# Gate biases added inside the projection matmuls and norm parameters spread by TensorE in PSUM, in place of broadcast loads; two buffers for h

### What does this kernel compute?

```python
def layer_norm(x, g, b):
    mu = jnp.mean(x, axis=-1, keepdims=True)
    xc = x - mu
    var = jnp.mean(xc * xc, axis=-1, keepdims=True)
    return xc * lax.rsqrt(var + LN_EPS) * g + b

def hybrid_layer(...):
    proj = x @ w_in                      # 512 x 1024 @ 1024 x 4352; the last 2048 columns are gate_logits
    ...
    gates = jax.nn.sigmoid(gate_logits + b_gate).reshape(B, S, 2, D)
    merged = gates[:, :, 0, :] * (ya @ w_proj_a) + gates[:, :, 1, :] * (yb @ w_proj_b)
    h = layer_norm(DN_ALPHA * x + merged @ w_out, ln1_g, ln1_b)
    y = peer_ffn(h, w_query, sub_keys, u_table, v_table)
    return layer_norm(DN_ALPHA * h + y, ln2_g, ln2_b)

def peer_ffn(h, ...):                    # 8 heads x 16 experts of 16384 for each token
    ...
    u = jnp.take(u_table, eb, axis=0)
    w = jax.nn.gelu(jnp.einsum('td,thkd->thk', hb, u)) * gb
    vv = jnp.take(v_table, eb, axis=0)
    return jnp.einsum('thk,thkd->td', w, vv)
```

### What does the change do?

- `b_gate`, `ln1` and `ln2` come once, as four rows of 1536 values in partitions 0, 32, 64 and 96. `tile_of` adds the gate bias with one more matmul into the projection's accumulation (a column of ones against the row); "gates" is gone from the stages, and ScalarE takes the sigmoid directly.
- `ln1_rows` and `ln2_rows` spread gain and bias of a norm over the partitions with four matmuls of one row by 512 columns; each norm is then two fused VectorE instructions that read PSUM. The first of them no longer waits for the root.
- `h`, `idx` and `gate` have two buffers each, taken in turn by blocks, in place of copies; `y_dve` begins as ALPHA * h, written by ScalarE, in place of a memset by VectorE; "begin" stands earlier in the first block's order.
- The rotation of weight buffers is 16 long in place of 18; the descriptor area that the program reserves in SBUF is 2048 bytes per partition in place of 4096. In `ORDER` "gates" is gone, `ln1_rows` comes right behind "outproj" and `ln2_rows` ahead of the last G2. The tiles of the late gates get their bias in the same way as the first block's.

```diff
@@ -57,15 +57,14 @@
 LOWEST = -3.0e38
 
 
-GATE_W, BRANCH_W, OUT_W, LN1_W, QUERY_W, N_W = 0, 1, 5, 9, 10, 18
-
-BUFFER = [0, 1, 2, 0, 1, 3, 2, 0, 1, 3, 2, 0, 1, 3, 2, 0, 1, 3]
+BRANCH_W, OUT_W, QUERY_W, N_W = 0, 4, 8, 16
+
...
-               + ["subln", "y_tiles", "y_copy", "gates", "sigmoid", "branches", "merge", "m_tiles", "m_copy", "outproj",
-                  "ln1", "h_tiles", "h_copy", "query0", "qq_copy0", "keys0", "query1", "s_copy0", "qq_copy1", "keys1",
+               + ["subln", "y_tiles", "y_copy", "sigmoid", "branches", "merge", "m_tiles", "m_copy", "outproj",
+                  "ln1_rows", "ln1", "h_tiles", "h_copy", "query0", "qq_copy0", "keys0", "query1", "s_copy0", "qq_copy1", "keys1",
                   "query2", "s_copy1", "top0", "qq_copy2", "keys2", "query3", "top1", "cand0", "best0", "s_copy2",
-                  "qq_copy3", "keys3", "s_copy3", "chooseA0", "exp0", "chooseB0", "chooseC0", "begin", "top2", "E",
-                  "top3", "cand1", "E", "best1", "E", "chooseA1", "exp1", "chooseB1", "E", "chooseC1", "begin_rest"])
+                  "qq_copy3", "keys3", "s_copy3", "begin", "chooseA0", "exp0", "chooseB0", "chooseC0", "top2", "E",
+                  "top3", "cand1", "E", "best1", "E", "chooseA1", "exp1", "chooseB1", "E", "chooseC1"])
...
-        bank = [ctx.enter_context(nc.psum_tensor(f"bank{i}", [P, 512], F32)) for i in range(8)]
+        psum = ctx.enter_context(nc.psum_tensor("psum", [P, 8 * 512], F32))
+        bank = [psum[:, i * 512:(i + 1) * 512] for i in range(8)]
...
-        h_new = sb("h_new", [P, D])
-        h_cur = sb("h_cur", [P, D])
+        h = [sb("h0", [P, D]), sb("h1", [P, D])]
...
+        ones = sb("ones", [P, P])
+        zeros = sb("zeros", [P, 2])
+
+        rows = sb("rows", [P, 3, 512])
...
-        idx_new = sb("idx_new", [P, SLOTS], I32)
-        idx_cur = sb("idx_cur", [P, SLOTS], I32)
-        gate_new = sb("gate_new", [P, SLOTS])
-        gate_cur = sb("gate_cur", [P, SLOTS])
+        idx = [sb("idx0", [P, SLOTS], I32), sb("idx1", [P, SLOTS], I32)]
+        gate = [sb("gate0", [P, SLOTS]), sb("gate1", [P, SLOTS])]
...
+            for i in range(4):
+                sp.dma_start(rows[32 * i:32 * i + 1, :, :].rearrange("p a c -> p (a c)"), rows_d[i:i + 1, :]
+                             ).then_inc(rows_landed, 16)
...
-            release = ([(gate_logits_ready, 2, 2)]
-                       + [(branch_ready, 4, n + 1) for n in range(4)]
+            release = ([(branch_ready, 4, n + 1) for n in range(4)]
                        + [(outproj_ready, 4, n + 1) for n in range(4)]
-                       + [(h_ready, 1, 1)]
                        + [(query_ready, 8, n + 1) for n in range(8)])
...
-                    if n == GATE_W:
-                        sp.dma_start(wbuf[:, 0, :], bgate_d.to_broadcast([P, 2 * D])).then_inc(landed, 16)
-                    elif n == LN1_W:
-                        sp.dma_start(whole[BUFFER[n]], ln1_d.to_broadcast([P, 2 * D])).then_inc(landed, 16)
-                    elif BUFFER[n] == 2:
-                        sp.dma_start(old_keys, wch_d[n - 1 - (n > LN1_W)].rearrange("p (b c) -> p b c", b=NB)
+                    if BUFFER[n] == 2:
+                        sp.dma_start(old_keys, wch_d[n].rearrange("p (b c) -> p b c", b=NB)
                                      ).then_inc(landed, 16)
                     else:
-                        sp.dma_start(whole[BUFFER[n]], wch_d[n - 1 - (n > LN1_W)]).then_inc(landed, 16)
+                        sp.dma_start(whole[BUFFER[n]], wch_d[n]).then_inc(landed, 16)
 
...
-                sp.wait_ge(chosen, 2 * b + 2)
-                sp.dma_start(ln2, ln2_d.to_broadcast([P, 2 * D])).then_inc(ln2_landed, 16)
...
-
-            def take(c, half):
-
-                cols = slice(half * SLOTS // 2, (half + 1) * SLOTS // 2)
-                pool.wait_ge(chosen, 2 * c + half + 1)
-                pool.sem_inc(waits_passed, 1)
-                nc.gpsimd.tensor_copy(idx_cur[:, cols], idx_new[:, cols]).then_inc(idx_taken, 1)
-                pool.wait_ge(idx_taken, 2 * c + half + 1)
-                pool.sem_inc(waits_passed, 1)
...
                 for half in range(2):
-                    take(c, half)
+                    pool.wait_ge(chosen, 2 * c + half + 1)
...
-                if name == "gates":
-
-                    if b == 1:
-                        dve.wait_ge(late_tiles_copied, (QG_CH + 2) * LATE)
-                    elif b == 0:
-                        dve.wait_ge(*tile_copied(NCH - 1, 0))
-                    landed(b, GATE_W)
-                    for n in range(2):
-                        g = proj[:, ds(b * COLS + GT + n * D, D)]
-                        v.tensor_tensor(g, g, wbuf[:, 0, n * D:(n + 1) * D], ALU.add).then_inc(gate_logits_ready, 1)
-                elif name == "rope":
+                if name == "rope":
...
                 elif name == "ln1":
+                    hb = h[b % 2]
...
-                        steps.did(v.bn_stats(stats[:, n, :], h_new[:, c]))
+                        steps.did(v.bn_stats(stats[:, n, :], hb[:, c]))
                     steps.pass_wait()
                     steps.alone(v.bn_aggr(mv[:], stats[:]))
-                    root_of(steps, b, 2, mv[:, 1:2], 1, 1.0, LN_EPS)
-                    steps.alone(v.tensor_scalar(h_new[:], h_new[:], mv[:, 0:1], rinv[:, 0:1], ALU.subtract, ALU.mult))
-                    landed(b, LN1_W)
-                    steps.alone(v.tensor_tensor(h_new[:], h_new[:], whole[BUFFER[LN1_W]][:, 0:D], ALU.mult))
-                    v.tensor_tensor(h_new[:], h_new[:], whole[BUFFER[LN1_W]][:, D:2 * D], ALU.add).then_inc(h_ready, 1)
+                    v.tensor_scalar(ss[:, 0:1], mv[:, 1:2], 1.0, LN_EPS, ALU.mult, ALU.add).then_inc(meansq_ready, 1)
+                    dve.wait_ge(ln1_rows_ready, 2 * b + 1)
+                    steps.did(v.scalar_tensor_tensor(hb[:], hb[:], mv[:, 0:1], psum[:, 6 * 512:8 * 512],
+                                                     ALU.subtract, ALU.mult))
+                    dve.wait_ge(roots_ready, 3 * b + 3)
+                    steps.alone(v.reciprocal(rinv[:, 0:1], root[:, 0:1]))
+                    dve.wait_ge(ln1_rows_ready, 2 * b + 2)
+                    v.scalar_tensor_tensor(hb[:], hb[:], rinv[:, 0:1], psum[:, 2 * 512:4 * 512], ALU.mult, ALU.add
+                                           ).then_inc(h_ready, 1)
                 elif name.startswith("top"):
...
-                    ins = v.tensor_tensor_reduce(out=u, in0=u, in1=h_cur[:], scale=1.0, scalar=0.0, op0=ALU.mult,
+                    ins = v.tensor_tensor_reduce(out=u, in0=u, in1=h[B // BATCHES % 2][:], scale=1.0, scalar=0.0, op0=ALU.mult,
...
+                if own:
+                    dve.wait_ge(y_begun, B // BATCHES + 1)
...
-            def begin(b):
-
-                hold["steps"].wait()
-                steps = hold["begin"] = Steps(dve, begin_step, b * BEGIN_STEPS)
-                steps.did(v.memset(y_dve[:], 0.0))
-                steps.did(v.tensor_copy(gate_cur[:, 0:SLOTS // 2], gate_new[:, 0:SLOTS // 2]))
-                steps.alone(v.tensor_copy(h_cur[:], h_new[:]))
-
-            def begin_rest():
-
-                hold["steps"].wait()
-                steps = hold["begin"]
-                steps.alone(v.tensor_copy(gate_cur[:, SLOTS // 2:], gate_new[:, SLOTS // 2:]))
-                assert steps.n == BEGIN_STEPS, steps.n
-
             def add_up(c):
 
                 steps = Steps(dve, fin_step, c * FIN_STEPS)
                 for n in range((c + 1) * SLOTS - RING, (c + 1) * SLOTS):
                     dve.wait_ge(*freed(n))
+                dve.wait_ge(y_begun, c + 1)
                 for n in range(2):
                     col = slice(n * 512, (n + 1) * 512)
-                    steps.did(v.scalar_tensor_tensor(y_out[:, col], h_cur[:, col], ALPHA, bank[n][:], ALU.mult, ALU.add))
-                steps.wait()
-                v.tensor_tensor(y_out, y_out, y_dve[:], ALU.add).then_inc(y_free, 1)
-                dve.wait_ge(y_free, c + 2)
+                    v.tensor_tensor(y_out[:, col], y_dve[:, col], bank[n][:], ALU.add).then_inc(y_free, 1)
+                dve.wait_ge(y_free, 2 * c + 2)
                 return steps
...
+                dve.wait_ge(ln2_rows_ready, c + 1)
+                steps.did(v.scalar_tensor_tensor(y_out, y_out, fmv[:, 0:1], psum[:, 2 * 512:4 * 512],
+                                                 ALU.subtract, ALU.mult))
                 dve.wait_ge(froot_ready, c + 1)
                 steps.alone(v.reciprocal(froot[:], froot[:]))
-                steps.alone(v.tensor_scalar(y_out, y_out, fmv[:, 0:1], froot[:, 0:1], ALU.subtract, ALU.mult))
-                dve.wait_ge(ln2_landed, 16 * min(c + 1, NB - 1))
-                steps.alone(v.tensor_tensor(y_out, y_out, ln2[:, 0:D], ALU.mult))
-                v.tensor_tensor(y_out, y_out, ln2[:, D:2 * D], ALU.add).then_inc(out_ready, 1)
```

(171 more changed lines are left out.)

7 lines of the change are left out of this document (removed), and 6 rows, old and new, of the table ORDER.

### What does the profiler show before the change?

How to read it: one execution, slowest core, us unless ns; L and a number is a source line. 1 busy time by engine, 2 the same in 40 slices (tenths; PEclk the granted TensorE clock), 3 DMA queues, 4 the chain that set the end, 5 groups by cost and what they waited for, 6 DMA issues and landing times.

```text
span 1889.4 us, 15409 instructions
## 1 busy us (share of the span) xinstructions
PE 1365.8 (72%) x4740; PEld 797.2 (42%) x4740; DVE 1358.2 (72%) x3063; ACT 373.6 (20%) x862; POOL 588.4 (31%) x525
## 2 busy tenths in 40 slices
PE   8988757997998863687767674877776565555564
PEld 7855553874664631243346321433454221111111
DVE  0324178778475688868677999778577989888887
ACT  0133011113442112344010111542011120000000
POOL 0000023333322322434332452434333344444441
PEclk9989888998998887798888886888988787777877
DMA  6331669998889977898999899989999898999995
GB/s 241 136 132 56 228 251 421 411 420 334 325 364 418 390 292 299 352 399 324 419 420 418 347 380 383 379 333 414 416 419 411 340 394 350 422 422 422 421 421 247
DMA packets 100226, 659.86 MB, mean 349 GB/s; under 512 B 10544, under 2 KB 11056, under 8 KB 23344
## 3 DMA queue, kind: packets, MB, share of 16 engines
q0 software_dynamic: 73728, 536.90, 69.9%
q1 hardware_dynamic: 26416, 121.98, 16.4%
HBM read 656.74 MB, written 2.10 MB: 349 GB/s over the span
## 4 chain that ended last, share of the span: by engine, by line
PE 39%; DVE 28%; DMA 23%; issue 5%; ACT 2%; POOL 1%; DVEq 0%; POOLq 0%; SPq 0%; ACTq 0%
DMA ring<-in_uv,idx_cur 20%; PE bank L1257 13%; DVE ring L841 11%; PE bank L1288 4%; PE bank L1087 4%; PE bank L1228 4%; PE bank L1214 3%; DVE y_dve L861 3%; PE bank L1096 2%; PE bank L1202 2%; PE bank L1185 2%; PE bank L1138 2%; DMA wbuf<-in_w_chunks 1%; POOL ring L533 1%; PE bank L1167 1%
## 5 line engine op out<-in xcount | busy, mean ns | idle before, releaser
L533 POOL DMA_INDIRECT ring<-in_uv,idx_cur x512 | 583.9, 1140 | 1003.8 <-PE bank L1257 902.0
L841 DVE CUSTOM_DVE_ANT_0 ring<-ring,h_cur 128x1024 f32<-128x1024 f32 x512 | 611.0, 1223 | 149.0 <-DMA ring<-in_uv,idx_cur 144.2
L1257 PE MATMUL bank<-ring,diag 128*128 128x512 f32 x628 | 355.6, 718 | 207.7 <-DVE diag L858 145.2
L1257 PE MATMUL bank<-ring,proj 128*128 128x512 f32 x620 | 359.7, 733 | 198.5 <-DVE proj L858 124.1
L1257 PEld LDWEIGHTS bank<-ring,proj 128*128 128x128 f32 x620 | 136.0, 231 | 404.2 <-DVE proj L858 173.0
L1257 PEld LDWEIGHTS bank<-ring,diag 128*128 128x128 f32 x628 | 135.0, 226 | 406.1 <-DVE diag L858 192.2
L861 DVE SCALAR_TENSOR_TENSOR y_dve<-ring,wts,y_dve 128x1024 f32<-128x1024 f32 x200 | 256.2, 1281 | 1.9
L1030 ACT ACTIVATE gelu<-dots 128x2 f32<-128x2 f32 x256 | 51.5, 203 | 964.1 <-DVE dots L841 963.5
L651 DVE TENSOR_REDUCE negmax<-bank 128x1 f32<-128x512 f32 x64 | 42.8, 688 | 81.9 <-PE bank L1138 81.5
L521 POOL COPY idx_cur<-idx_new 128x64 int32<-128x64 int32 x8 | 4.1, 510 | 268.0 <-DVE idx_new L832 268.0
L850 DVE TENSOR_TENSOR wts<-gelu,gate_cur 128x2 f32<-128x2 f32 x256 | 41.3, 161 | 63.5 <-ACT gelu L1030 61.5
(11 more groups left out here) (156 smaller groups left out, 1362.7 us busy)
## 6 DMA issues: line engine op xcount, KB each, us to landing
wbuf<-in_w_chunks SPq DMA_DIRECT2D x36, 1024.0 KB, 10.1
proj<-in_w_chunks SPq DMA_DIRECT2D x28, 1024.0 KB, 11.4
ring<-in_w_in SPq DMA_DIRECT2D x17, 1024.0 KB, 5.1
wbuf<-in_w_in SPq DMA_DIRECT2D x12, 1024.0 KB, 9.0
ring<-in_uv,idx_cur POOLq DMA_INDIRECT x512, 11.6
wbuf<-in_b_gate SPq DMA_DIRECT2D x4, 1024.0 KB, 7.4
work<-in_w_chunks SPq DMA_DIRECT2D x16, 256.0 KB, 11.2
proj<-in_ln SPq DMA_DIRECT2D x4, 1024.0 KB, 9.3
```

The costliest lines, as they stand in the source:

```text
L533: nc.gpsimd.indirect_dma_start(out=slot(n), out_offset=None, in_=uv_d, in_offset=bass.IndirectOffsetOnAxis(ap=idx_cur[:, i:i + 1], axis=0) ...
L841: ins = v.tensor_tensor_reduce(out=u, in0=u, in1=h_cur[:], scale=1.0, scalar=0.0, op0=ALU.mult, op1=ALU.add, accum_out=dots[:, n % STAGED: ...
L1257: ins = t_.matmul(bank[j][:], diags[n % STAGED], slot(n)[:, D + j * 512:D + (j + 1) * 512], start=False, stop=False, skip_group_check=True)
```

### How fast was the old version?

| what | value |
|---|---|
| time, median of 3 runs | 1891.07 us (1889.52 to 1892.79) |
| the profiled execution | 1891.61 us, span 1889.4 us |
| TensorE matmul busy | 1365.8 us (72%), 4740 matmuls |
| VectorE busy | 1358.2 us (72%), 3063 instructions |
| ScalarE busy | 373.6 us (20%) |
| GpSimd busy | 588.4 us (31%) |
| DMA | 659.86 MB, mean 349 GB/s |
| of it the gathers | 536.90 MB, 69.9% of 16 engines' span |
| of it the plain loads and stores | 121.98 MB, 16.4% |
| mean granted TensorE clock | 0.854 |
| chain that ended last | TensorE 39%, VectorE 28%, DMA 23%, issue 5%, ScalarE 2% |

### Did it help?

Change in run time: -0.36%.

The changed kernel took 1881.7 us (median of 8 runs, 1878.23 to 1887.03) beside 1889.28 us before (8 runs): a ratio of 0.9964 with a 95% interval of 0.9948 to 0.9979. It is faster by 0.36%, some 7 us of the 21 that were forecast. The profiled execution of the changed kernel is the slowest of its eight (1887.03 us, span 1884.9), 5.3 us over its median; the one of before took 1891.61 us (span 1889.4), 2.3 over its own. So the two traces differ by 4.6 us where the medians differ by 7.6.

What follows compares the result with a forecast made beforehand. From 430 us on, gather traffic was taken to bind, with VectorE where other stages run between gathers. 1891 less 19 (overlapping savings) and 2 (tail) gave 1870 us, range 1855 to 1885; first-block gains about offset the bias matmuls.

Steps and rivals of the forecast that it cites:

- 20 bias matmuls on the path: First block and late projection, where TensorE is the bottleneck: some 20 of 32 bias matmuls cost 4.4 us, at 0.22 us each.
- taken for hidden: TensorE's 32 bias matmuls and 32 of 512 columns, 7 + 14 us, nearly all hidden except some 20 bias matmuls.
- VectorE gives back 4.6 us there: First block: VectorE saves gates 2.4, norm 0.6 and begin 1.6 us, about as much as the bias matmuls cost there.
- DMA savings of 24 us: Behind 430 us: nine broadcast loads fewer, 9.4 MB at 389 GB/s, save 24 us if every byte counts.
- VectorE savings of 20 us: Three blocks with gathers: fewer additions, copies, memset and norm passes save VectorE near 6.8 us a block, 20 us.
- worth 19 together: From 430 us on: DMA and VectorE savings overlap, since each one's idle time is where the other binds; 19 us, not 44.
- twelve: Whole kernel: twelve broadcast loads of 1024 KB leave the DMA engines, nine of them behind 430 us.
- Where DMA alone sets the pace: Last stretch, gathers alone: traffic binds, with DMA engines busy 0.94 of the time at 389 GB/s.
- the tail: Behind the last gather: wholly on the path, loses about 1.9 us (addition 1.25, norm 0.6).
- The strongest way to the other side: Every block: spreading matmuls and y_dve waits delay TensorE's slot sums, ring slots free later; 1897 us; chance of slower 0.05.

### Why was the prediction right in its direction and wrong in its size?

The prediction was 1870 us, a gain of 21; measured were 1881.7 us against 1889.3, a gain of 7.6. The main cause of the outcome: the gate biases, moved into the projection as 32 one-row matmuls, cost 22 us of the gain. With these matmuls left out the changed kernel took 1859.3 us, about 30 us under the kernel before; with them it took 1881.7. Half of the cost is their form: the same 32 matmuls over 128 rows in place of one gave 1870.6. The prediction had priced them at 4.4 us.

- **What it said of TensorE: 20 bias matmuls on the path at 0.22 us each, 4.4 us. This is the step that failed.** It divided the late projection's busy time by the instructions, but a float32 matmul of the program is two instructions there, so its own row gives 0.44 us. The form with one active row costs still more: 0.62 us, and 0.20 in what follows. Measured on the chain: 0.82 us each, 9.8 us for the twelve in the late projection, and 4.6 for the eight in the first block (the last gate tile ended at 161.9 us in place of 157.3); there 64-row matmuls follow, which are dear to enter with or without a bias, and only the 0.62 counts. The twelve in block 1's attention were taken for hidden; the delay grew there by another 4 us up to the 80th gather. At that gather (numbered through the kernel, 128 a block) the changed kernel was 17.1 us behind the kernel before, and 2.5 us ahead of it without the bias matmuls: 19.6 us.
- **Why one row is so dear.** From start to start, a step from one matmul instruction to the next is 216 ns at 256 columns. Around a bias matmul four steps are 304 to 320 ns: into it, within it, out of it, and the one behind. The same sum done over 128 partitions (one column of the identity repeated as weights, zeros in the unused rows) has 216 ns in all four and took 1870.6 us, with nothing else changed but the clearing of the row buffer. So the row count of the operands sets the price, not the added accumulation step. More exactly it is a change of the row count: in the kernel before, a step from a full matmul to one with 64 active rows is 309 to 310 ns as well (13 of 13), so its trace had a row for this surplus. The weight loads show where it comes from. Between full matmuls a load starts 1 to 2 ns behind the start of the matmul ahead, so it is hidden; for a one-row matmul behind a full one it starts 308 ns behind it, 2 ns before its own matmul, and the second load follows 108 ns later. Why the load is not started earlier stays open. The Trainium skill, page "TensorE: Matmul & The Clock Gate", section "LDWEIGHTS (loading the stationary operand)", states columns/1.2 ns for a weight load, whatever its rows, which makes an estimate of 107 ns for 128 columns. The 108 ns between two loads agree with it, and the recorded loads are about as long with one row (181 to 184 ns) as with 128 (190 ns). The surplus of 88 to 104 ns at each step is near one such load. The same page's table under "Why this matters for your kernels" has a single matmul with 32 rows at the same time as one with 128. That is one matmul by itself; between full ones, one with a single row cost 0.82 us here and the one with 128 rows 0.43.
- **What it said of the first block: VectorE gives back 4.6 us there.** Without the bias matmuls the first gather's dot started only 2.8 us earlier than before. The gate additions and one norm pass were indeed gone, but behind the norm the chain ran over TensorE's query matmuls and then ScalarE, which now writes `y_dve` (0.94 us, half of what is missing) just ahead of a 1.28 us function table load (L988) and the exponentials that the first experts wait for. The rest was not isolated. The chain of the changed kernel there:

```profile
259.08 7.15 PE psum L1220 x64
266.23 0.73 issue
266.96 1.14 PE psum L1232 x8
268.13 0.60 ACT work L981
268.73 0.94 ACT y_dve L1018
269.69 1.28 ACT L988
270.98 0.27 ACT cv L988
```

- **What it said of the middle: DMA savings of 24 us and VectorE savings of 20 us overlap and are worth 19 together.** The sum was a little low, and its larger part was not where it was put. Between gathers 80 and 384 the profiled execution of the changed kernel wins 18.3 us, that of the kernel without the bias matmuls 29.6, and that of the one with 128-row bias matmuls 25.1. Put together with the medians, the stretch is worth an estimated 21 to 25 us. Cutting nine broadcast loads out of the kernel before, and nothing else, gave 8 us (ratio 0.9959, 0.9943 to 0.9976; 10 by the medians), a third of their time at the full rate. That VectorE's lighter work brings the rest, 11 to 17 us, was not isolated; it is what is left. No row gave the 19, so that it came near is in part luck. Of the broadcast loads there were eleven in all, not twelve (659.86 - 648.36 = 11.5 MB); nine of them do lie behind 430 us, so no term depends on it.
- **Where DMA alone sets the pace, nothing changes.** From gather 384 to 511 both kernels need 312.2 us, with no load of either kind in the stretch.
- **What it said of the tail: 1.9 us.** From the start of the last dot to the end it is 13.1 us for 16.5. The change accounts for 2.4 of these 3.4 us: from the end of the last slot sums on it is 9.1 us for 11.5, since besides the addition (1.25) and the norm pass (0.6) the wait for the root is now hidden behind the first fused pass. The other 1.0 us is the last slot sums on TensorE, 2.00 for 3.01 us, and does not belong to the change: the same four instructions took 2.98 us in the kernel without the bias matmuls and 2.00 in the kernel before with nine small loads. It goes with the clock granted in those microseconds: 1.00 where they took 2.00 us, 0.64 and 0.65 where they took 3.01 and 2.98, and 0.50 (3.80 us) in the kernel with the spreading cut down. The end of the chain, before and after:

```profile
1874.95 3.01 PE bank L1257 x4
...
1882.63 0.21 ACT froot L1052
1882.84 0.02 issue
1882.87 0.17 DVE froot L905
1883.04 0.03 issue
1883.07 0.82 DVE work L906
1883.89 0.02 issue
1883.91 1.24 DVE work L908
1885.17 1.22 DVE work L909
```

```profile
1873.78 2.00 PE psum L1259 x4
...
1879.25 1.19 DVE work L865
1880.43 0.09 DVE froot L868
1880.52 0.02 issue
1880.55 1.28 DVE work L869
```

- **The strongest way to the other side, spreading matmuls and the wait for y_dve that hold up the slot sums, was not what happened.** With the spreading cut from 512 columns to 2 the ratio to before was 0.9957 (0.9943 to 0.9972), against 0.9964 (0.9948 to 0.9979) with it. That tests the columns alone; but with the bias matmuls left out, and spreading and waits in place, the kernel gained 30 us, more than the 21 forecast, so little can have been lost there. TensorE did take gain away, but in the projection of the gates, where it was the chain, not at the ring.

### What carries over to other kernels?

Work moved to an engine is priced by the stretch that it lands in: 22 us went mostly into the gate projections, where TensorE was the chain, though it is idle a quarter of the span. Take the price of an instruction from the same form, rows and count of instructions per program-level operation included, and from the same neighbours: the steps from 128 to 64 active rows in the trace of the kernel before already had the surplus. Where no row has the form, widen the range. A bias added in PSUM between full matmuls is cheaper with full-height operands (0.43 us) than with one row (0.82 us).

### What did the runs show of the hardware that was not expected?

- A float32 matmul of 256 columns with one active row, between full ones, lengthens four steps from one instruction's start to the next from 216 to between 304 and 320 ns: it costs 0.82 us where the one with 128 rows costs 0.43.
- A change of the number of active rows from one matmul to the next leaves the weight load no longer hidden: behind a full matmul of 256 columns, one with 64 rows starts after 309 to 310 ns and one with 128 rows after 216, and the load starts 1 to 3 ns before its own matmul in place of some 214.
- Weights given as one column repeated 128 times (a step of zero) load and multiply as fast as ordinary ones: 216 ns from start to start.
- VectorE's fused pass over 1024 elements with one operand in PSUM took 1271 to 1281 ns, against 1224 to 1226 for a plain multiplication or addition in SBUF and 812 for the pass with two scalars: fusing three passes into two saves 0.7 of 3.26 us, not a third.
- The same four slot-sum instructions of 512 columns took 2.00 us at a granted clock of 1.00 (2.4 GHz) and 3.80 at 0.50 (1.2 GHz), so two profiled executions can differ by 1 to 2 us in the tail with no change in it.
